# Output products of the first two token tiles moved from the output projection into the end of the recurrence, in PSUM banks shared by both phases

## The chip, the core and the metric

The kernel runs on one core of a Trainium2 chip. The metric is the device time of one execution, in microseconds. Three executions of the kernel before took 1579.11, 1580.27 and 1586.65 us (median 1580.27).

## The reference

One layer of a hybrid network over a prompt of 1024 tokens and 64 sampled tokens (8 sequences of 8), in float32. A projection of the normalized input feeds three mixers: a recurrence over time (RWKV-7, 4 heads of 64), a gated MLP, and stick-breaking attention (8 heads of 64). Their outputs, 256 + 256 + 512 columns, are joined, projected and added to the input; a norm and a router for 16 experts in 4 groups follow, and then the experts. What matters here is the end of the recurrence and the step behind it:

```python
def rwkv_step(S, inp):
    r, dec, k, v, a_vec, b_vec = inp
    Sa = jnp.einsum('bhij,bhj->bhi', S, a_vec)
    S = S * dec[:, :, None, :] + Sa[..., None] * b_vec[:, :, None, :] + v[..., None] * k[:, :, None, :]
    y = jnp.einsum('bhij,bhj->bhi', S, r)
    return S, y
...
    mixed = jnp.concatenate([y_rwkv, y_gmlp, y_sb], axis=-1) @ lw['w_out']
    x = x + gate1 * mixed
    h2 = rms_norm(x, lw['norm2_g']) * (1.0 + scale2) + shift2
    moe = hier_moe(h2.reshape(B * T, D_MODEL), lw['router_g_w'], lw['router_g_b'], lw['router_e_w'],
...
```

## The kernel before

The kernel is written by hand, engine by engine: each phase is a block with one program per engine, and semaphores order them. A phase ends with a barrier of all engines (`Phase.__exit__`, line 105 in the trace), behind which the next phase's programs start; its tiles in SBUF and PSUM are given back there. The tokens stand in nine tiles: eight of 128 prompt rows and one of the 64 sampled rows. `mT` holds the mixers' outputs with features on the partitions (8 chunks `k` of 128 features by 1088 tokens), and `w_out` the output weights, 1024 x 1024, loaded early in the recurrence's phase (line 942).

**The recurrence** (`rwkv_chunks`, names `rc_`) goes in nine turns: turn 0 the sampled rows, turn n token tile n - 1, in two chunks of 64 tokens. Its matmuls are 64 x 64 by 64 and all are issued by `mm` (line 957). Turn n builds the chunk matrices of tile n - 1 while the state is carried through tile n - 2 (`of_u`, `without_u`, `with_u`, for each chunk) and the tile before that is normalized: `mean_of` and `square_sum_of` on TensorE, `norm_steps` on VectorE (center, two reciprocals, scale, gate) and `square_of`, `root_of`, `affine_of` on ScalarE; six steps for each turn, counted by the semaphore `normed`, the last of which writes the gated rows into `mT[:, 0:2]`. Behind the nine turns stands the last part: the state through the last tile, the normalization of the last two tiles, and the turning of the final state. All eight PSUM banks are the phase's own: 0 the first matrices and X, 1 the second ones and W, 2 U, 3 the state's change, 4 y, 5 and 6 the powers, 7 the inverse and the sums.

**The output projection** (`out_project`, names `op_`) starts by issuing its loads: the modulation rows (gate, gain, shift), the first two tiles of x, the router's weights (line 2254 and 2255, behind POOL's clearing of `wr`), the rest of x; POOL issues 24 small loads of the sampled rows' modulation. POOL also copies the token rows of each tile from `mT` into `m_t`, two buffers, because TensorE's loop reaches the tiles by a register (`stage`, line 2278). TensorE makes a tile's product in two halves of 512 columns (`product`, line 2298; eight matmuls of 128 x 128 by 512, which the profile shows as two records each), into one of two pairs of banks (`ps_o`). VectorE (`norm`) waits for the router's and the modulation's loads before anything else (line 2425), then for each tile: gate times product (2452), add to x (2454), ScalarE's squares and root, scale (2462) and shift (2465) to `op_h`. TensorE turns `op_h` (`turn`, 2319), ScalarE keeps it, TensorE multiplies it by the router weights by groups (`route`, 2330), ScalarE keeps that, and TensorE adds the groups (`add`, 2339); VectorE keeps the logits (2470). VectorE's order is norm(0), norm(1), logits(0), norm(2), logits(1) and so on to norm(8), logits(7), logits(8); logits(n) waits for add(n).

TensorE's order before: product(0), product(1); then for n = 0 to 5: turn(n), add(n - 1), product(n + 2) half 0, route(n), product(n + 2) half 1; then turn(6), add(5), the sampled rows' product (line 2310), route(6); turn(7), add(6), route(7); turn(8), add(7), route(8), add(8). A product of tile n + 2 waits until the product of tile n is gated, since it writes the same banks.

The experts' phase starts with the routing of all tokens on VectorE, behind the barrier.

Of the kernel before, what the change touches and what calls it, by code (L numbers as in the profile page):

```python
# [16 lines left out]
ALU = mybir.AluOpType  # L17
# [3 lines left out]
P = 128  # L21
D = 1024
KT = D // P
# [60 lines left out]
def wait_apart(eng, sem, value, passed):  # L84


    eng.wait_ge(sem, value)
    eng.sem_inc(passed, 1)

# [784 lines left out]
def rwkv_chunks(nc, T, keep):  # L874
# [14 lines left out]
    with Phase(nc, "rc") as ph:  # L889
# [17 lines left out]
        bank = [ph.ps(f"bank{x_}", [P, 512]) for x_ in range(8)]  # L907
# [22 lines left out]
        with nc.Block() as block:  # L930
# [24 lines left out]
            def _(pe):  # L955
# [243 lines left out]
                square_sum_of(TURNS - 1)  # L1199
# [1020 lines left out]
def out_project(nc, T, keep, mod_rows, h2_rows):  # L2220
# [4 lines left out]
    with Phase(nc, "op") as ph:  # L2225
        w, w_loaded = keep["w_out"], keep["w_out_loaded"]
# [7 lines left out]
        m_t = ph.sb("m_t", [P, 2, KT, P])  # L2234
# [3 lines left out]
        ps_o, ps_h, ps_l = ph.ps("ps_o", [P, 2, D]), ph.ps("ps_h", [P, KT, P]), ph.ps("ps_l", [P, 512])  # L2238
        ps_r = ph.ps("ps_r", [P, 512])
        names = ("gate_loaded mod_s_loaded r_loaded mod_loaded gains staged product_done gated_done x1_done sq_done ms_done rt_done rstd_done "  # L2240
# [4 lines left out]
        with nc.Block() as block:  # L2245
# [24 lines left out]
            @block.gpsimd  # L2270
            def _(pool):
                nc.gpsimd.memset(wr[:, :, :], 0.0).then_inc(s["padded"], 1)
                pool.sem_inc(s["product_done"], 2)

                def stage(n, u, r):
                    m = rows_of(n)
                    pool.wait_ge(s["product_done"], n + 1)
                    nc.gpsimd.tensor_copy(m_t[:, u, :, 0:m], mT[:, :, bass.ds(n * P, m)]).then_inc(s["staged"], 1)  # L2278

                each(pool, 2, stage)  # L2280
                for what, dst in ((2, gate), (4, gain), (3, shift)):
                    load_mod_sampled(pool, dst["s"], mod_rows, what, s["mod_s_loaded"])
                with pool.Fori(1, NT // 2) as i:
                    for u in range(2):
                        stage(i * 2 + u, u, i)
                stage(NT, NT % 2, NT // 2)

            @block.tensor
            def _(pe):

                def product(n, u, half):
                    m, lo = rows_of(n), half * 512
                    if half == 0:
                        pe.wait_ge(s["staged"], n + 1)
                        pe.wait_ge(s["gated_done"], n + 1)
                    pe.wait_ge(w_loaded[half], 16)
                    for k in range(KT):
                        last = nc.tensor.matmul(ps_o[0:m, u, lo:lo + 512], m_t[:, u, k, 0:m], w[:, k, lo:lo + 512],  # L2298
                                                start=(k == 0), stop=(k == KT - 1))
                    if half:  # L2300
                        last.then_inc(s["product_done"], 1)

                def product_sampled(n, u):

                    pe.wait_ge(s["staged"], n + 1)
                    pe.wait_ge(s["gated_done"], n + 1)
                    for k in range(KT):
                        for half in range(2):
                            rows, at = slice(half * NS, half * NS + NS), slice(half * 512, half * 512 + 512)
                            last = nc.tensor.matmul(ps_o[rows, u, at], m_t[:, u, k, 0:NS], w[:, k, at],  # L2310
# [30 lines left out]
                def both(n, u, r, first=False, sampled=False):  # L2341

                    turn(n, u)
                    if not first:
                        add(n - 1)
                    if sampled:
                        product_sampled(n + 2, u)
                        route(n, u)
                        return
                    product(n + 2, u, 0)  # L2350
                    route(n, u)
                    product(n + 2, u, 1)

                for n in range(2):
                    product(n, n, 0)
                    product(n, n, 1)
                pe.wait_ge(s["r_padded"], 1)
                both(0, 0, 0, first=True)
                both(1, 1, 0)
                with pe.Fori(1, (NT - 2) // 2) as i:  # L2360
                    both(i * 2, 0, i)
                    both(i * 2 + 1, 1, i)
                both(NT - 2, 0, 0, sampled=True)
                for n in (NT - 1, NT):
                    turn(n, n % 2)
                    add(n - 1)
                    route(n, n % 2)
# [46 lines left out]
            def _(dve):  # L2414
# [19 lines left out]
                def norm(n, u, r):  # L2434
# [8 lines left out]
                    dve.wait_ge(s["product_done"], n + 3)  # L2443
                    if after_two(n):
                        dve.wait_ge(x_loaded[1], 32)
                    if group == "s":
                        for half in range(2):
                            at = slice(half * 512, half * 512 + 512)
                            last = nc.vector.tensor_tensor(gated[0:m, u, at], ps_o[half * NS:half * NS + NS, u, at], gate[group][0:m, at], ALU.mult)
                        last.then_inc(s["gated_done"], 1)  # L2450
                    else:
                        nc.vector.tensor_tensor(gated[0:m, u, :], ps_o[0:m, u, :], gate[group][0:m, :], ALU.mult).then_inc(s["gated_done"], 1)
# [553 lines left out]
def build(nc, T, scratch):  # L3006
# [4 lines left out]
    with Phase(nc, "all") as whole:  # L3011
# [8 lines left out]
        with Phase(nc, "rwkv") as rw:  # L3020
# [4 lines left out]
            with Phase(nc, "kv") as kv:  # L3025
# [13 lines left out]
                sampled_attention(nc, T, keep)  # L3039
            rwkv_chunks(nc, T, keep)  # L3040
# [7 lines left out]
        out_project(nc, T, keep, mod_rows, h2_rows)  # L3048
        experts(nc, T, keep, mod_rows, h2_rows, slot_rows)
# [49 lines left out]
```

## Time and profile before

| | us |
|---|---|
| median of three executions | 1580.27 |
| the profiled execution | 1573.23 |
| its span, first to last instruction | 1571.5 |
| recurrence's phase | 828.4 to 1025.3 |
| of it, behind the nine turns | 1008.7 to 1025.3 |
| output projection's phase | 1026.4 to 1173.5 |
| experts and the rest | 1174.4 to 1571.5 |

Times in the profile count from the span's start. Matmul records are pipelined and their ends are modelled, so the distance between two starts on TensorE is the better measure of what a group of matmuls takes. The granted clock is 1.00 at 2.4 GHz and 0.50 at 1.2 GHz. An instruction's idle time and the one that released it stand in brackets at the end of a line of the timeline.

### The profile page before, as it was taken

To read this page: it belongs to the slowest core of one execution; us is meant where nothing else is said; L and a number is where in the kernel's file an instruction comes from. 1 tells how busy PE (TensorE), PEld (TensorE's weight loads), DVE (VectorE), ACT (ScalarE), POOL (GpSimd) and SP (SyncE) were. 2 spreads that over 40 slices of the span, in tenths; PEclk is the share of its full clock that TensorE was granted. 3 is DMA by queue.
4 is the path that set the end of the run, shared out by engine and by line. 5 is a ranking of instruction groups with operands and counts; after the bars stand their busy time and mean duration, and the time that the engine had idled before them with its cause. 6 is when DMAs were issued, how large, how long until landed. Compare 5 with 4: busy or idle time off the path is not lost. (4 is left out here: it accounts for less than half of the span.)

```text
span 1571.5 us, 29011 instructions
## 1 busy us (share of the span) xinstructions
PE 1343.4 (85%) x10641; PEld 774.5 (49%) x10641; DVE 624.0 (40%) x1214; ACT 424.9 (27%) x860; POOL 131.9 (8%) x338
## 2 busy tenths in 40 slices
PE   5999799989999999957877999789962999999945
PEld 3554455445353535335546888634432555555522
DVE  4202427613626272733333455523344222222217
ACT  3101134113636372723331233201120111111113
POOL 0100110000101010100000000040000111010031
PEclk9999899999999999969997999989985999999978
DMA  9202032721010100066743000080003658846775
GB/s 363 73 0 74 21 93 94 270 83 42 1 41 1 41 1 15 1 215 231 244 167 122 16 4 4 5 233 37 34 34 153 242 199 310 300 161 239 270 247 198
DMA packets 87505, 191.66 MB, mean 122 GB/s; under 512 B 17995, under 2 KB 41042, under 8 KB 77811
## 3 DMA queue, kind: packets, MB, share of 16 engines
q1 hardware_dynamic: 74004, 158.09, 28.9%
q0 software_dynamic: 6256, 20.71, 3.9%
q10 hardware_dynamic: 7152, 11.55, 2.3%
q8 instruction: 66, 1.08, 0.3%
q14 instruction: 27, 0.22, 0.0%
HBM read 163.01 MB, written 27.31 MB: 121 GB/s over the span
## 5 line engine op out<-in xcount | busy, mean ns | idle before, releaser
L2671 PE MATMUL ex_ps_g<-all_mT,ex_xt 128*64 128x256 f32 x1344 | 157.3, 388 | 16.9 <-DMA all_mT<-in_exp_wu 15.5
L2671 PEld LDWEIGHTS ex_ps_g<-all_mT,ex_xt 128*64 128x64 f32 x1344 | 97.6, 139 | 64.2 <-issue 12.6
L1692 PE MATMUL at_ps_z<-all_hT,mix_v_g 128*128 128x363 f32 (+1 forms) x384 | 122.3, 477 | 4.4 <-PEq L105 4.4
L2298 PE MATMUL op_ps_o<-all_hT,op_m_t 128*128 128x512 f32 x256 | 116.1, 609 | 7.6 <-POOL op_m_t L2278 7.6
L577 PE MATMUL rp_ps<-all_hT,rp_w 128*128 128x384 f32 (+1 forms) x336 | 109.0, 480 | 8.3 <-DMA rp_w<-in_w_in 8.3
L1841 DVE TENSOR_SCALAR at_zc<-at_ps_z,at_bias 128x512 f32<-128x512 f32 (+3 forms) x96 | 54.5, 613 | 136.2 <-PE at_ps_z L1708 135.4
L1692 PEld LDWEIGHTS at_ps_z<-all_hT,mix_v_g 128*128 128x128 f32 x384 | 73.6, 193 | 51.8 <-issue 11.1
L341 PE MATMUL fr_big<-all_mT,all_hT 128*128 128x256 f32 (+3 forms) x288 | 94.9, 493 | 3.0 <-DVE all_hT L394 3.0
L577 PEld LDWEIGHTS rp_ps<-all_hT,rp_w 128*128 128x128 f32 x336 | 63.5, 193 | 55.1 <-issue 11.7
L2688 PE MATMUL ex_ps_y<-all_hT,ex_hid_T 128*64 128x512 f32 x336 | 80.5, 599 | 2.0 <-issue 1.2
L2298 PEld LDWEIGHTS op_ps_o<-all_hT,op_m_t 128*128 128x128 f32 x256 | 48.7, 194 | 66.0 <-issue 58.0
L2865 DVE COPY ex_hid<-ex_ps_g 64x256 f32<-64x256 f32 x42 | 17.9, 427 | 144.8 <-PE ex_ps_g L2671 144.8
L341 PEld LDWEIGHTS fr_big<-all_mT,all_hT 128*128 128x128 f32 (+1 forms) x288 | 54.0, 188 | 43.3 <-issue 38.2
L1735 PE MATMUL at_ps_z<-at_sp,all_neg_from 128*128 128x512 f32 (+3 forms) x192 | 74.8, 512 | 0.0
L1801 ACT ACTIVATE at_A<-at_ps_z,at_bias 128x512 f32<-128x512 f32 (+3 forms) x96 | 54.5, 580 | 42.7 <-PE at_ps_z L1735 42.2
L2725 ACT ACTIVATE ex_hid<-ex_ps_g 64x256 f32<-64x256 f32 x42 | 15.9, 378 | 175.1 <-PE ex_ps_g L2671 175.1
L1994 PE MATMUL sa_ps_t<-all_ident,all_hT 128*128 128x128 f32 x256 | 42.8, 322 | 17.4 <-DMA all_hT<-in_cache_k 11.3
L1849 DVE SCALAR_TENSOR_TENSOR at_sp<-at_ps_z,at_bias,at_zc 128x512 f32<-128x512 f32 (+3 forms) x96 | 55.4, 610 | 4.7 <-ACT at_zc L1794 4.6
L1708 PE MATMUL at_ps_z<-at_qk 64*128 64x512 f32 (+3 forms) x192 | 42.9, 530 | 10.9 <-ACT at_k_tok L1824 5.2
L1735 PEld LDWEIGHTS at_ps_z<-at_sp,all_neg_from 128*128 128x128 f32 x192 | 31.3, 189 | 41.9 <-issue 38.4
L1794 ACT ACTIVATE at_zc<-at_zc 128x512 f32<-128x512 f32 (+3 forms) x96 | 50.2, 523 | 3.0
L1994 PEld LDWEIGHTS sa_ps_t<-all_ident,all_hT 128*128 128x128 f32 x256 | 33.2, 163 | 32.6 <-issue 20.8
(478 smaller groups left out, 2032.5 us busy)
## 6 DMA issues: line engine op xcount, KB each, us to landing
all_mT<-in_exp_wg SPq DMA_DIRECT2D x17, 1024.0 KB, 4.9
all_mT<-in_exp_wu SPq DMA_DIRECT2D x17, 1024.0 KB, 8.0
all_hT<-in_exp_wd SPq DMA_DIRECT2D x17, 1024.0 KB, 8.0
all_hT<-in_cache_k SPq DMA_DIRECT2D x64, 256.0 KB, 4.2
sa_v<-in_cache_v SPq DMA_DIRECT2D x64, 256.0 KB, 5.0
slot_rows<-ex_y ACTq DMA_DIRECT2D x84, 128.0 KB, 5.4
mix_v_g<-in_w_mod SPq DMA_DIRECT2D x8, 1024.0 KB, 5.1
rp_w_mod<-in_w_mod SPq DMA_DIRECT2D x8, 1024.0 KB, 5.7
```

The lines of the kernel that those rows point to most:

```text
L341: last = nc.tensor.matmul(big[0:m, n % 2, col:col + hi - lo], hT[:, k, n * P:n * P + m], wv[:, k, lo:hi], start=(k == 0), stop=(k == KT - 1))
L577: last = nc.tensor.matmul(ps[:, i % SLOTS, 0:hi - lo], w[:, n % 2, k, :], hT[:, k, lo:hi], start=(k == 0), stop=(k == KT - 1))
L1692: last = nc.tensor.matmul(third(x_, c), w[:, x_, k, :], hT[:, k, lo:hi], start=(k == 0), stop=(k == KT - 1))
L1735: nc.tensor.matmul(z_of(b), neg_from[:, :], sp_[:, b % BUF, cols(b)], start=False, stop=True, skip_group_check=True).then_inc(g["cum_done" ...
L1794: nc.scalar.activation(z, z, ACT.Ln, bias=1.0).then_inc(g["ln_done"], 1)
L1801: nc.scalar.activation(A[:, b % BUF, cols(b)], z_of(b), ACT.Exp, bias=bias[:, head:head + 1]).then_inc(g["a_done"], 1)
L1841: nc.vector.tensor_scalar(zc[:, b % BUF, cols(b)], z_of(b), bias[:, head:head + 1], CLIP, ALU.add, ALU.min).then_inc(g["z_clipped"], 1)
L1849: nc.vector.scalar_tensor_tensor(sp_[:, b % BUF, cols(b)], z_of(b), bias[:, head:head + 1], zc[:, b % BUF, cols(b)], ALU.add, ALU.max).the ...
L1994: last = nc.tensor.transpose(ps_t[:, n % 2, f * P:(f + 1) * P], k[:, u, n, f * P:(f + 1) * P], ident[:, :])
L2298: last = nc.tensor.matmul(ps_o[0:m, u, lo:lo + 512], m_t[:, u, k, 0:m], w[:, k, lo:lo + 512], start=(k == 0), stop=(k == KT - 1))
L2671: final = nc.tensor.matmul(ps_g[rows, u, 0:DE], xt[:, k, HALVES[u]], w1[:, u, x_, k, :], start=(k == 0), stop=(k == KT - 1))
L2688: final = nc.tensor.matmul(ps_y[rows, u, :], hid_T[:, k, :], wd[:, u, k, x_ * (D // 2):(x_ + 1) * (D // 2)], start=(k == 0), stop=(k == FK ...
```

## The change

All eight banks become one PSUM tile, `keep["banks"]`, that lives through both phases. The product of tile n goes to banks 0 and 1 for an even n and to 5 and 6 for an odd one; the projection's transposes take banks 2 and 3, its logits 4 and 7. In the recurrence's last part TensorE makes the products of tile 0 in four pieces and those of tile 1 in two, between the steps that are there, each first piece behind waits for the weights, for the tile's normalized rows and for the last readers of the banks. In the projection these two products are gone, TensorE's loop is written out, and its matmuls read `mT` in place, so POOL's copies and their semaphore go. The first half of a later tile's product, and the sampled rows' product, now stand ahead of `turn` and `add`. No load is moved.

```diff
+def out_banks(keep, u):
+    at = (0, 5)[u]
+    return keep["banks"][:, at:at + 2, :].rearrange("p b c -> p (b c)")
+def out_product(nc, keep, n, half, ks):
+    m, lo = rows_of(n), half * 512
+    for k in ks:
+        last = nc.tensor.matmul(out_banks(keep, n % 2)[0:m, lo:lo + 512], keep["mT"][:, k, n * P:n * P + m],
+                                keep["w_out"][:, k, lo:lo + 512], start=(k == 0), stop=(k == KT - 1), skip_group_check=True)
+    return last
...
@@ rwkv_chunks, TensorE
-                state_of(TURNS - 1, 0)
-                mean_of(TURNS - 2)
-                state_of(TURNS - 1, 1)
-                square_sum_of(TURNS - 2)
-                state_of(TURNS - 1, 2)
-                mean_of(TURNS - 1)
+                def projected(n, half, ks=range(KT)):
+                    if ks[0] == 0:
+                        pe.wait_ge(keep["w_out_loaded"][half], 16)
+                        pe.wait_ge(g["normed"], STEPS_OF_NORM * (n + 2))
+                        if n == 0:
+                            pe.wait_ge(g["x_kept"], TURNS)
+                            pe.wait_ge(g["w_kept"], TURNS)
+                        else:
+                            pe.wait_ge(g["l_kept"], squarings[TURNS] + TURNS)
+                            pe.wait_ge(g["n_kept"], squarings[TURNS])
+                    out_product(nc, keep, n, half, ks)
+                n = TURNS - 1
+                of_u(n, 0)
+                without_u(n, 0)
+                projected(0, 0, range(0, 4))
+                with_u(n, 0)
+                mean_of(n - 1)
+                projected(0, 0, range(4, KT))
+                of_u(n, 1)
+                without_u(n, 1)
+                projected(0, 1, range(0, 4))
+                with_u(n, 1)
+                square_sum_of(n - 1)
+                projected(0, 1, range(4, KT))
+                mean_of(n)
                 pe.wait_ge(g["s_kept"], 2 * (TURNS - 1) + 1)
                 for f in range(2):
                     last = by_head(ones(2)[:, f, :], S[:, 0, f, :], I2)
                 last.then_inc(g["prompt_turned"], 1)
-                square_sum_of(TURNS - 1)
+                projected(1, 0)
+                square_sum_of(n)
+                projected(1, 1)
...
@@ out_project, GpSimd: pool.sem_inc(s["product_done"], 2), stage() and its calls go
...
@@ out_project, TensorE
-                for n in range(2):
-                    product(n, n, 0)
-                    product(n, n, 1)
-                pe.wait_ge(s["r_padded"], 1)
-                both(0, 0, 0, first=True)
-                both(1, 1, 0)
-                with pe.Fori(1, (NT - 2) // 2) as i:
-                    both(i * 2, 0, i)
-                    both(i * 2 + 1, 1, i)
-                both(NT - 2, 0, 0, sampled=True)
-                for n in (NT - 1, NT):
-                    turn(n, n % 2)
-                    add(n - 1)
-                    route(n, n % 2)
+                pe.sem_inc(s["product_done"], 2)
+                pe.wait_ge(s["r_padded"], 1)
+                for n in range(NT + 1):
+                    u = n % 2
+                    if n + 2 < NT:
+                        product(n + 2, 0)
+                    elif n + 2 == NT:
+                        product_sampled()
+                    turn(n, u)
+                    if n:
+                        add(n - 1)
+                    if n + 2 < NT:
+                        product(n + 2, 1)
+                    route(n, u)
                 add(NT)
...
@@ out_project, VectorE: the norm of tile n waits for product_done n + 1 (was n + 3)
```

## Rows read from the trace of the kernel before

**Rows 1.** The page: busy us of each engine, its share, instructions.

```profile
PE 1343.4 (85%) x10641; PEld 774.5 (49%) x10641; DVE 624.0 (40%) x1214; ACT 424.9 (27%) x860; POOL 131.9 (8%) x338
```

**Rows 2.** Windows; columns: stretch, length, each engine's busy time (records), clock, DMA share, GB/s.

```profile
990.00:1000.00 10.00, 10.00 (x331) 10.00 (x329) 4.69 (x14) 2.83 (x8) 0.00 (x0) 1.00 0.02 5
...
1008.70:1025.30 16.60, 6.57 (x152) 5.79 (x152) 8.78 (x18) 4.13 (x11) 0.00 (x0) 0.74 0.03 5
...
1026.44:1027.91 1.47, 0.00 (x1) 0.00 (x1) 0.38 (x2) 0.00 (x0) 1.40 (x3) 0.50 0.29 56
...
1027.91:1034.00 6.09, 6.09 (x8) 2.58 (x9) 0.00 (x0) 0.00 (x0) 6.08 (x11) 0.51 0.99 313
...
1034.00:1047.27 13.27, 13.27 (x33) 5.86 (x32) 1.23 (x2) 0.00 (x0) 8.34 (x16) 1.00 0.98 238
...
1073.78:1089.38 15.60, 15.60 (x59) 7.42 (x58) 5.46 (x7) 2.65 (x5) 1.04 (x1) 1.00 0.09 35
```

**Rows 3.** Timeline of the recurrence's last part: start, length, engine, line.

```profile
1008.78 0.45 PE L957 MATMUL rc_bank<-rc_X,rc_inv 64*64 64x64 f32 x8 [0.58 <-ACT rc_W L1204]
...
1019.21 1.12 PE L957 MATMUL rc_bank<-rc_sq,all_head_ones 64*64 64x128 f32 x8 [4.46 <-ACT rc_sq L1212]
...
1024.83 0.42 DVE L1319 TENSOR_TENSOR all_mT<-rwkv_R,rwkv_g 128x256 f32<-128x256 f32 x1
```

**Rows 4.** Timeline of the projection's start, loads to the first norm.

```profile
1026.44 0.35 SPq L165 DMA_DIRECT2D op_gate_p<-mod_rows  x1
...
1026.82 2.01 POOL L2278 COPY op_m_t<-all_mT 128x1024 f32<-128x1024 f32 x2
...
1046.01 1.23 DVE L2425 SCALAR_TENSOR_TENSOR op_gain_p<-op_gain_p,op_g 128x1024 f32<-128x1024 f32 x1 [18.65 <-DMA op_wr<-in_router_e_w]
...
1047.27 1.23 DVE L2452 TENSOR_TENSOR op_gated<-op_ps_o,op_gate_p 128x1024 f32<-128x1024 f32 x1
...
1052.91 1.22 DVE L2465 TENSOR_TENSOR op_h<-op_h,op_shift_p 128x1024 f32<-128x1024 f32 x1
```

**Rows 5.** Timeline of TensorE in the projection's first period.

```profile
1027.91 30.65 PE L2298 MATMUL op_ps_o<-all_hT,op_m_t 128*128 128x512 f32 x64 [7.58 <-POOL op_m_t L2278]
...
1058.40 1.04 PE L2319 MATMUL op_ps_h<-all_ident,op_h 128*128 128x128 f32 x8
...
1059.27 7.03 PE L2298 MATMUL op_ps_o<-all_hT,op_m_t 128*128 128x512 f32 x16
...
1066.23 0.64 PE L2330 MATMUL op_ps_r<-op_ht,op_wr 128*32 128x128 f32 x16
...
1066.81 7.13 PE L2298 MATMUL op_ps_o<-all_hT,op_m_t 128*128 128x512 f32 x16
...
1073.78 1.04 PE L2319 MATMUL op_ps_h<-all_ident,op_h 128*128 128x128 f32 x8
```

**Rows 6.** Timeline of the projection's end, tile 6's transposes to the next phase.

```profile
1151.80 1.04 PE L2319 MATMUL op_ps_h<-all_ident,op_h 128*128 128x128 f32 x8
...
1152.67 0.30 PE L2339 MATMUL op_ps_l<-op_add_groups,op_by_group 128*128 128x20 f32 x2
...
1152.90 7.09 PE L2310 MATMUL op_ps_o<-all_hT,op_m_t 128*64 128x512 f32 x32
...
1153.12 0.18 DVE L2470 TENSOR_TENSOR all_logits<-op_ps_l,op_br 128x20 f32 x1 [8.26 <-PE op_ps_l L2339]
...
1153.38 1.23 DVE L2452 TENSOR_TENSOR op_gated<-op_ps_o,op_gate_p 128x1024 f32<-128x1024 f32 x1
...
1159.91 0.64 PE L2330 MATMUL op_ps_r<-op_ht,op_wr 128*32 128x128 f32 x16
...
1170.12 1.11 PE L2319 MATMUL op_ps_h<-all_ident,op_h 64*128 64x64 f32 x8 [6.78 <-DVE op_h L2465]
...
1171.17 0.61 PE L2339 MATMUL op_ps_l<-op_add_groups,op_by_group 128*128 128x20 f32 x2
...
1173.36 0.17 DVE L2470 TENSOR_TENSOR all_logits<-op_ps_l,op_br 64x20 f32<-64x20 f32 x1 [1.37 <-PE op_ps_l L2339]
```

More of the change, by code:

```diff
@@ L906, in rwkv_chunks @@
         S_out, S_out_prompt = UVm, U_s
-        bank = [ph.ps(f"bank{x_}", [P, 512]) for x_ in range(8)]
+        bank = [keep["banks"][:, x_, :] for x_ in range(8)]
         def pairs(b):
@@ L2237, in out_project @@
         ss, ms, rt, rstd = (ph.sb(x_, [P, 2]) for x_ in ("ss", "ms", "rt", "rstd"))
[L2238 to L2240 removed]
+        ps_h = keep["banks"][:, 2:4, :].rearrange("p b c -> p (b c)").rearrange("p (k t) -> p k t", k=KT)
+        ps_l, ps_r = keep["banks"][:, 4, :], keep["banks"][:, 7, :]
+        names = ("gate_loaded mod_s_loaded r_loaded mod_loaded gains product_done gated_done x1_done sq_done ms_done rt_done rstd_done "
                  "scaled h2_done turned ht_kept padded r_padded in_groups groups_kept routed logits_kept")
@@ L2272, in _, with product, product_sampled @@
                 nc.gpsimd.memset(wr[:, :, :], 0.0).then_inc(s["padded"], 1)
[L2273 to L2280, printed above, removed]
                 for what, dst in ((2, gate), (4, gain), (3, shift)):
                     load_mod_sampled(pool, dst["s"], mod_rows, what, s["mod_s_loaded"])
[L2283 to L2286, printed above, removed]
             @block.tensor
             def _(pe):
-                def product(n, u, half):
-                    m, lo = rows_of(n), half * 512
+                def product(n, half):
                     if half == 0:
-                        pe.wait_ge(s["staged"], n + 1)
                         pe.wait_ge(s["gated_done"], n + 1)
[L2296 to L2299, printed above, removed]
+                    last = out_product(nc, keep, n, half, range(KT))
                     if half:
                         last.then_inc(s["product_done"], 1)
-                def product_sampled(n, u):
-                    pe.wait_ge(s["staged"], n + 1)
-                    pe.wait_ge(s["gated_done"], n + 1)
+                def product_sampled():
+                    pe.wait_ge(s["gated_done"], NT + 1)
                     for k in range(KT):
@@ L2309, in product_sampled @@
                             rows, at = slice(half * NS, half * NS + NS), slice(half * 512, half * 512 + 512)
-                            last = nc.tensor.matmul(ps_o[rows, u, at], m_t[:, u, k, 0:NS], w[:, k, at],
+                            last = nc.tensor.matmul(out_banks(keep, NT % 2)[rows, at], mT[:, k, SEQ:TOK], w[:, k, at],
                                                     start=(k == 0), stop=(k == KT - 1))
@@ L3039, in build @@
                 sampled_attention(nc, T, keep)
+            products = Phase(nc, "oc")
+            keep["banks"] = products.ps("banks", [P, 8, 512])
             rwkv_chunks(nc, T, keep)
@@ L3048, in build @@
         out_project(nc, T, keep, mod_rows, h2_rows)
+        products.__exit__()
         experts(nc, T, keep, mod_rows, h2_rows, slot_rows)
```

17 lines of the change are left out of this document (4 added, 13 removed).

## The prediction, made before the changed kernel ran

> **What bounds the kernel now.** I read the page first: TensorE is busy 85% of the span and no other engine reaches half of that [rows 1]. That says little about this edit, which touches two adjoining stages, the end of the recurrence and the output projection, so I cut that stretch into windows and then read the order of its instructions.
>
> In the recurrence's last part TensorE is not the bound. Between 1008.70 and 1025.30 us it is busy 6.57 of 16.60 us, and the granted clock falls from 1.00 to 0.50 while it waits [rows 2]. What ends last there is the chain of the last normalization, VectorE and ScalarE in turn, whose last instruction ends at 1024.83 + 0.42 = 1025.25 [rows 3]. The next phase's first DMAs, POOL and ScalarE work start 1.19 us later, at 1026.44, all at once [rows 3, 4]: a barrier stands between, and not one load of the projection is issued before it.
>
> In the projection TensorE has work without a break from 1027.91 on: 64 records for the first two tiles until 1058.40, then a regular period of 15.60 us per tile [rows 2, 5]. Under those first 30 us lies something that the kernel needs as much as the products: VectorE can do nothing with a tile until the loads have landed. It sat idle 18.65 us and was released at 1046.01 by the router weights [rows 4], while the DMA engines were busy 0.98 or more throughout [rows 2]. So the first two tiles' products cover a load phase of some 20 us. After the last product, VectorE bounds: from the logits of tile 5 (1153.12) to those of the sampled rows (1173.36) it is one chain through the two last norms [rows 6], and the experts' phase begins with VectorE's work on all logits.
>
> **The change part by part.**
>
> *Products moved into the recurrence.* A half of a tile is 16 records. It takes 1066.23 - 1059.27 = 6.96 us at full clock, with the change of shape at its start [rows 5]. Four halves are 27.8 us; two of them are cut in two pieces, which I count 0.1 us each (6.96 less 16 records at 0.429, which is 27.4 / 64; the 27.4 is the stretch 1027.91 to 1058.40 less the half-clock loss below): 28.0 us. The waits added to TensorE's queue don't hold it: the W copies are what released its first matmul at 1008.78 [rows 3], their weights are loaded early in the phase, and tiles 0 and 1 are normalized turns earlier. What is queued behind each piece on TensorE are with_u, the sums and the state's transpose, so VectorE and ScalarE get those later: by TensorE's order the normalization of tile 6 waits for 16 + 8 records, and the last square sums for all but one half of the products.
>
> So the part becomes TensorE's. Its own work there: the profile's busy time says 6.57 us, of which about 0.5 is the half clock of the last sums (1.12 us long), so at most 6.1 [rows 2, 3]. The records overlap, though: in the stretch 990 to 1000, without a gap, 331 records took 10.00 us, 30.2 ns each, and 152 of them would be 4.6 us [rows 2]. I take 5.4 us, the middle. The Trainium skill says the same of the measure ("Trainium Kernel Development and Optimization", Performance Expectations): matmul busy time is a bad metric, since matmuls are pipelined. By the busy time TensorE would end 0.7 us later than I say, by that rule 0.8 us earlier.
>
> TensorE then runs without a break from 1008.78: 5.4 + 28.0 = 33.4 us, to 1042.2. The normalization ends before that: from the last square sums to its end were 1025.25 - 1019.21 = 6.0 us [rows 3], and in the new order a half tile of 6.96 us follows those sums. The phase ends at 1042.2 instead of 1025.25: **+16.9 us** (16.1 to 17.6). Only 28.0 - 16.9 = 11 us of the products find room.
>
> *First two products gone from the projection.* What is late next is the loads. Nothing of their issue changes but POOL's: its two staging copies (2.01 us, [rows 4]) go, so its 24 small loads start 2 us sooner. They share engines that are busy 0.29 until 1027.91 and 0.99 after [rows 2]; I count nothing and allow 1 us both ways. So, from the phase's start at 1026.44, tile 0's products are gated at 1047.27 + 1.23, which is +22.1 us [rows 4], and only then may the product of tile 2 start, since it writes the same banks. TensorE has idled 22 us by then and starts at half clock, as at 1027.91, where 6.09 us ran at 0.51 [rows 2]: +3.0 us. Then: tile 2 half 0 6.96 + 3.0, to 32.0; transposes of tile 0 0.87 (1058.40 to 1059.27), to 32.9 (its rows are normalized at 1054.13, that is 27.7); half 1, 6.97, to 39.9; routing 0.58, to 40.5 [rows 4, 5]. Five periods of 15.60 (same work in another order), to 118.5 [rows 2].
>
> The Trainium skill's Best Practices (the same page) ask to overlap DMA with compute, and that speaks against this edit: here the compute that covered the loads is moved ahead of them. The trace bears it out by the 18.65 us that VectorE alone waits.
>
> *The new order in a period.* Before, a period is transposes, adding of the last tile's logits, half, routing, half; now the first half comes ahead of the transposes. In the steady periods this costs nothing: VectorE's work on a tile is 5.46 us of 15.60 [rows 2], and the next tile's norm, which it can only start after the logits of the tile before the last, begins some 9 us after its product (routing 0.58, half 6.96, transposes and adding some 1.3) where it was 1.5, and at 6.9 us of length still ends 7 us before its transposes. At the end it does cost. Iteration 6 makes the sampled rows' product, 1159.91 - 1152.90 = 7.01 us [rows 6], and this now stands ahead of the transposes and the adding of tile 5's logits, for which VectorE waits before it starts the norm of tile 7. So: 118.5 + 7.0 + 1.3 (1151.80 to 1153.12, [rows 6]) = 126.8 us from the phase's start to tile 5's logits. Before it was 1153.12 - 1026.44 = 126.7. **+0.1 us**: the 6.9 us that TensorE's queue gains by fewer products (22.1 + 3.0 us of waiting and half clock in place of 32.0 us) are given back at the tail.
>
> *After that* the chain on VectorE is as before, with one thing more. TensorE has nothing to do for some 6 us before the transposes of tile 7; before they came right behind its routing. It waited 6.78 us before the sampled rows' transposes and the two records behind them then took 0.61 us where they take 0.30 [rows 6], so I add a doubled 0.9 us: **+0.9 us** (0 to 1.1).
>
> *The rest* costs nothing or is off the path: POOL's seven later copies, which lay beside TensorE's periods, the unrolled loop (the straight-line code of the first two tiles ran without a gap while the DMA engines were full [rows 2, 5]), and mT read in place, rows of 128 as before.
>
> Sum: 16.9 + 0.1 + 0.9 = **+17.9 us**. The profiled execution took 1573.23 us with a span of 1571.5, so it should become 1591.1. The runs before have a median of 1580.27, 7 us above the profiled one; the difference should carry over: **1598.2 us**.
>
> **The rivals.**
> *Late product without a price* (the tail's order). If something else than tile 5's logits held the norm of tile 7, the 6.9 us would stay gained: +11, 1591. For it: TensorE's queue does end earlier. Against it: tile 5's logits end at 1153.30 and gating starts at 1153.38, though tile 7's product had been done since 1151.80 [rows 6].
> *The barrier does not wait for TensorE*, the other side: not slower. If the loads could start when VectorE and ScalarE are done, with TensorE still working on its products, they would land as before, and TensorE, done at 1042.2, would only wait for the gating at 1048.5: +0.1 + 0.9, 1581, within 0.5%. Its place is the phase's end, its price the whole 16.9 us, and it decides if the loads are issued before TensorE's last record. Against it: everything in the trace starts together after 1025.25, TensorE's own queue included [rows 3, 4]. A gain above that needs loads that land sooner still, and no part of the edit does that.
> *Small and large matmuls in turn cost more*, or the clock doesn't stay up. The pieces follow 64-row matmuls, a change that the trace doesn't show; the nearest is routing to product, 0.58 us for 16 small records [rows 5], which hides no more than a few tenths. A microsecond at each of eight such changes would make it +26, 1606. The products at half clock would be far beyond; against it, the clock is 1.00 until TensorE starves [rows 2].
>
> **How the numbers follow.** The forecast, with the bounds of its terms (16.1 to 17.6; loads 1 us both ways; tail 0 to 1.1), is +15 to +20: 0.80. The price-free tail: 0.07. The barrier: 0.05. Above +21: 0.08. About 0.5% (8 us) is what a measurement of this kernel can tell from no change. Slower by more than that are the forecast, the tail's rival and the upper one, less a little: 0.93. Same: 0.05. Faster, by something that none of these names: 0.02. The range takes in the tail's rival below, and above the forecast's bound of +20 with some of the 7.5 us that the runs before lie apart: 1590 to 1604.
>
> **What would show it.** In the changed profile: TensorE without a gap from about 1008.8 to 1042 at clock 1.00, its last record there about 2 us behind VectorE's; the projection's first DMA near 1043; VectorE idle some 18 us until the router weights, and TensorE idle 22 us with it; the sampled rows' product ahead of tile 6's transposes, and VectorE waiting for tile 5's logits behind it; a TensorE gap before tile 7's transposes. It would be wrong if the projection's DMAs are issued before TensorE's last record, if the loads land in clearly less than 19 us, or if the recurrence's part takes much more or less than 33 us.

## The result, and the profile after

The changed kernel takes 1601.14 us (median of four executions; 1598.82 to 1604.46), the kernel before 1579.69 us (also of four) on the same chip. The ratio is 1.0125, 95% interval 1.0098 to 1.0152: slower by 1.25%. The profiled execution took 1598.82 us with a span of 1597.1 (before 1573.23 and 1571.5).

The page's first part says almost nothing, as before [rows 1]: the same work is done, only POOL's nine copies are gone.

```profile
PE 1343.3 (84%) x10641; PEld 772.9 (48%) x10641; DVE 623.9 (39%) x1214; ACT 424.8 (27%) x860; POOL 124.7 (8%) x329
```

The stretch that the edit touches shows the loss. I cut it at instructions that both kernels have. **A** runs from the first matmul of the recurrence's last part to the projection's first DMA, **B** from there to the logits of tile 5, **C** from those to the sampled rows' logits.

| us | A | B | C | sum |
|---|---|---|---|---|
| before [rows 3, 4, 6] | 17.66 | 126.68 | 20.24 | 164.58 |
| after | 35.80 | 125.50 | 21.05 | 182.35 |
| difference | +18.14 | -1.18 | +0.81 | +17.77 |
| forecast | +16.9 | +0.1 | +0.9 | +17.9 |

**A.** Windows of the kernel after (stretch, length, busy time and records of PE, PEld, DVE, ACT, POOL, clock, DMA share, GB/s): the recurrence's last part, the wait behind it, and the first records of tile 2's product.

```profile
1013.52:1048.20 34.68, 34.68 (x216) 17.07 (x216) 8.86 (x18) 4.15 (x11) 0.00 (x0) 1.00 0.02 3
1049.32:1070.38 21.06, 0.00 (x1) 0.03 (x1) 2.93 (x5) 0.00 (x0) 12.81 (x25) 0.56 0.88 268
1070.38:1076.40 6.02, 6.02 (x8) 2.61 (x9) 3.94 (x5) 1.35 (x3) 0.00 (x0) 0.55 1.03 344
```

The part that held TensorE 6.57 of 16.60 us [rows 2] now holds it all of 34.68 us at clock 1.00. Then TensorE has nothing for 21 us while the DMA engines are 0.88 busy, and its next records run at clock 0.55. The timeline (start, length, engine, line; in brackets the idle time and its releaser) shows what stands in whose way.

```profile
1013.52 0.45 PE L972 MATMUL oc_banks<-rc_X,rc_inv 64*64 64x64 f32 x8 [0.57 <-ACT rc_W L1242]
...
1014.83 3.70 PE L101 MATMUL oc_banks<-all_hT,all_mT 128*128 128x512 f32 x8
...
1018.46 0.33 PE L972 MATMUL oc_banks<-rc_U,rc_tok 64*64 64x64 f32 x4
...
1019.19 0.29 DVE L1368 TENSOR_TENSOR rc_S_sum<-rc_S,oc_banks 128x128 f32<-128x128 f32 x1 [4.59 <-PE oc_banks L972]
...
1033.58 7.13 PE L101 MATMUL oc_banks<-all_hT,all_mT 128*128 128x512 f32 x16
...
1040.65 0.65 PE L972 MATMUL oc_banks<-rc_sq,all_head_ones 64*64 64x128 f32 x8
...
1041.23 7.13 PE L101 MATMUL oc_banks<-all_hT,all_mT 128*128 128x512 f32 x16
...
1045.80 0.42 DVE L1357 TENSOR_TENSOR all_mT<-rwkv_R,rwkv_g 128x256 f32<-128x256 f32 x1
...
1049.32 0.35 SPq L180 DMA_DIRECT2D op_gate_p<-mod_rows  x1
```

The piece of eight records at 1014.83 holds back the state's update, for which VectorE waits 4.59 us. The last square sums come 27.1 us after the part's first matmul (1040.65 - 1013.52); before it was 10.4 (1019.21 - 1008.78, [rows 3]). VectorE's last instruction ends at 1046.22 and TensorE's last record at about 1048.2 (16 records of 0.43 us from 1041.23, with the change of shape at their start; by the profile's modelled end it is 1041.23 + 7.13 = 1048.36). Not one DMA of the projection is issued before that.

**B and C.** The kernel after, the projection's start and end.

```profile
1067.75 1.22 DVE L2431 SCALAR_TENSOR_TENSOR op_gain_p<-op_gain_p,op_g 128x1024 f32<-128x1024 f32 x1 [17.53 <-DMA op_wr<-in_router_e_w]
...
1070.38 9.79 PE L101 MATMUL oc_banks<-all_hT,all_mT 128*128 128x512 f32 x16 [22.01 <-DVE op_gated L2458]
...
1080.00 1.04 PE L2338 MATMUL oc_banks<-all_ident,op_h 128*128 128x128 f32 x8
...
1166.43 7.09 PE L2329 MATMUL oc_banks<-all_hT,all_mT 128*64 128x512 f32 x32
...
1173.45 1.09 PE L2338 MATMUL oc_banks<-all_ident,op_h 128*128 128x128 f32 x8
...
1174.82 0.18 DVE L2476 TENSOR_TENSOR all_logits<-oc_banks,op_br 128x20 f32 x1 [8.36 <-PE oc_banks L2358]
...
1182.00 1.97 PE L2338 MATMUL oc_banks<-all_ident,op_h 128*128 128x128 f32 x8 [5.70 <-DVE op_h L2471]
...
1195.87 0.17 DVE L2476 TENSOR_TENSOR all_logits<-oc_banks,op_br 64x20 f32<-64x20 f32 x1 [1.37 <-PE oc_banks L2358]
```

VectorE is released by the router weights again, 18.43 us behind the first DMA (before 19.57, [rows 4]); TensorE has been idle 22.01 us when it starts tile 2, 21.06 us behind the first DMA. At the end the sampled rows' product stands ahead of tile 6's transposes and the adding behind them, for which VectorE waits 8.36 us, as it did before (8.26, [rows 6]): with less to do, TensorE's queue is no earlier where it counts.

**The rest of the span** I do not count to the change. It is 1571.5 - 164.58 = 1406.9 us in the profile of before, 1414.7 in that of after, and between 1412.6 and 1426.4 in those of the eight experiments below, in no order of their edits. Of the 7.8 us between the first two, 4.7 stand ahead of the last part (1013.52 against 1008.78) and 3.1 behind C. The experiments reach the last part between 1008.49 (e6) and 1021.90 us (e8); one with the same shared banks (e5) does so at 1008.81, so the banks do not cost those 4.7 us. What makes the rest differ from execution to execution stays open, and the profile of before simply has the shortest. So the stages above are read to tenths of a microsecond, the whole time by its interval only; the profiles' 25.6 us and the medians' 21.5 are, as I read them, the stages' 17.8 and that scatter.

The whole times follow the stages only roughly. In e2, e5 and e7 the stages' difference to before (+15.2, -10.2 and +9.4 us) lies about 1 us outside the interval of the whole time's difference (+16.4 to +29.1, -9.0 to -2.1, +10.4 to +19.3), each time below it. Each stage is read in one execution, before's too; a few microseconds outside the stages, or between one execution and another, are not explained.

### The profile page after: what moved, and what is told of

Same layout as the page of the kernel before. It is cut to its first block and busy times, and to the rows that moved or that the text cites. A ratio compares the mean times of both kernels' runs of the same rounds, so it can differ in the third digit from the quotient of the medians.

```text
span 1597.1 us, 28970 instructions
## 1 busy us (share of the span) xinstructions
PE 1343.3 (84%) x10641; PEld 772.9 (48%) x10641; DVE 623.9 (39%) x1214; ACT 424.8 (27%) x860; POOL 124.7 (8%) x329
## 5 line engine op out<-in xcount | busy, mean ns | idle before, releaser
L101 PE MATMUL oc_banks<-all_hT,all_mT 128*128 128x512 f32 x256 | 117.1, 610 | 22.0 <-DVE op_gated L2458 22.0
L1730 PEld LDWEIGHTS at_ps_z<-all_hT,mix_v_g 128*128 128x128 f32 x384 | 73.3, 193 | 51.5 <-issue 10.6
L101 PEld LDWEIGHTS oc_banks<-all_hT,all_mT 128*128 128x128 f32 x256 | 48.2, 194 | 78.8 <-issue 78.6
L2871 DVE COPY ex_hid<-ex_ps_g 64x256 f32<-64x256 f32 x42 | 17.9, 427 | 146.9 <-PE ex_ps_g L2677 146.9
L2032 PE MATMUL sa_ps_t<-all_ident,all_hT 128*128 128x128 f32 x256 | 43.1, 323 | 17.9 <-DMA all_hT<-in_cache_k 11.8
```

Source lines behind the costliest of these rows:

```text
L101: last = nc.tensor.matmul(out_banks(keep, n % 2)[0:m, lo:lo + 512], keep["mT"][:, k, n * P:n * P + m], keep["w_out"][:, k, lo:lo + 512], s ...
L1730: last = nc.tensor.matmul(third(x_, c), w[:, x_, k, :], hT[:, k, lo:hi], start=(k == 0), stop=(k == KT - 1))
L2032: last = nc.tensor.transpose(ps_t[:, n % 2, f * P:(f + 1) * P], k[:, u, n, f * P:(f + 1) * P], ident[:, :])
```

## The experiments

My theory: (1) the pieces turn the last part into TensorE's, since they stand ahead of the chain, and the barrier behind it keeps the loads from starting; (2) most of what the projection saves by it is taken by the loads' wait; (3) what TensorE's queue would still save is lost at the tail, where the sampled rows' product stands ahead of the transposes.

**e1: the sampled rows' product back behind the transposes** (step 3 alone).

```diff
                     if n + 2 < NT:
                         product(n + 2, 0)
-                    elif n + 2 == NT:
-                        product_sampled()
                     turn(n, u)
                     if n:
                         add(n - 1)
                     if n + 2 < NT:
                         product(n + 2, 1)
+                    elif n + 2 == NT:
+                        product_sampled()
```

> The changed kernel, with one thing of the new order undone: in iteration 6 the transposes of tile 6 and the adding of tile 5's logits stand ahead of the sampled rows' product again. I read three stretches of the profile: A, from the last part's first matmul to the projection's first DMA (17.7 us before, 35.8 changed); B, from there to tile 5's logits (126.7, 125.5); C, from there to the sampled rows' logits (20.2, 21.1). Theory (the product of the sampled rows holds up VectorE's norm of tile 7, and TensorE's idle time behind it costs the clock): A 35.8, B 118.5 (7.0 less), C 20.3 (0.8 less), in all 7.8 us less than the changed kernel, about +10 us against before. Rival (the tail's order has no price): B and C as in the changed kernel.

Measured: A 35.80, B 118.94, C 20.26; 1591.05 us, ratio to before 1.0069 (1.0050 to 1.0088). The tail of e1's timeline:

```profile
1171.36 1.09 PE L2338 MATMUL oc_banks<-all_ident,op_h 128*128 128x128 f32 x8
...
1172.52 7.09 PE L2329 MATMUL oc_banks<-all_hT,all_mT 128*64 128x512 f32 x32
1172.73 0.18 DVE L2476 TENSOR_TENSOR all_logits<-oc_banks,op_br 128x20 f32 x1 [1.43 <-PE oc_banks L2358]
...
1180.11 1.09 PE L2338 MATMUL oc_banks<-all_ident,op_h 128*128 128x128 f32 x8
```

VectorE's wait for tile 5's logits is 1.43 us instead of 8.36, B is 6.56 us shorter, and tile 7's transposes follow TensorE's work in 1.09 us instead of 1.97 behind an idle time, which is C's 0.79. Shown: this place in the order costs 7.35 us in the changed kernel, or 7.7 when one counts that e1's VectorE was released 0.33 us later behind the first DMA (18.76 us against 18.43).

**e2: the router's weights and biases loaded in the recurrence** (is it they that VectorE waits for?).

```diff
@@ rwkv_chunks, SyncE, behind the loads of w_out (POOL clears keep["wr"] in the same phase)
+                sp.wait_ge(keep["padded"], 1)
+                sp.dma_start(wr[:, :, 0:NGR], T["router_g_w"].rearrange("(k p) n -> p k n", p=P)).then_inc(keep["router_loaded"], 16)
+                sp.dma_start(wr[:, :, NGR:NL], T["router_e_w"].rearrange("(k p) n -> p k n", p=P)).then_inc(keep["router_loaded"], 16)
...
@@ out_project, SyncE
-                sp.wait_ge(s["padded"], 1)
-                sp.dma_start(wr[:, :, 0:NGR], T["router_g_w"].rearrange("(k p) n -> p k n", p=P)).then_inc(s["r_loaded"], 16)
-                sp.dma_start(wr[:, :, NGR:NL], T["router_e_w"].rearrange("(k p) n -> p k n", p=P)).then_inc(s["r_loaded"], 16)
```

> The changed kernel, with the router's weights and bias loaded (and their tile cleared) in the recurrence's phase, where the DMA engines are nearly idle; all else stays. Theory (TensorE's wait at the projection's start is the wait for these loads, whose many small pieces come last): A 35.8; VectorE is released some 13 us after the projection's first DMA instead of 18.4 (an estimate: what is left, 3.8 MB, at the 313 GB/s of that stretch before), B 120 (4 to 7 less), C 21; in all about 5 us less than the changed kernel. Rival (another load lands as late, or the wait is for something else): nothing changes.

Measured: A 35.80, B 122.92, C 21.05. The size is a miss: B is 2.6 us shorter, not 5.5. E2's timeline, projection's start:

```profile
1053.53 0.35 SPq L180 DMA_DIRECT2D op_gate_p<-mod_rows  x1
...
1054.90 0.61 SPq L180 DMA_DIRECT2D op_shift_p<-mod_rows  x1
1055.56 0.46 SPq L2300 DMA_DIRECT2D all_x<-in_x_prompt  x1
...
1069.69 1.22 DVE L2436 SCALAR_TENSOR_TENSOR op_gain_p<-op_gain_p,op_g 128x1024 f32<-128x1024 f32 x1 [15.25 <-DMA op_shift_p<-mod_rows]
```

VectorE is released at 16.16 us instead of 18.43, now by the modulation's shift, which the changed kernel issues just ahead of the router weights. So the router weights were the last load that it waited for, but they are not the whole load phase. The edit does one thing more, which my estimate of 13 us left out: it also brings the rest of x forward. The changed kernel's SyncE takes 7.53 us to issue the router's expert weights and comes to that load, 3072 KB, only 10.57 us behind the first DMA:

```profile
1052.32 7.53 SPq L2292 DMA_DIRECT2D op_wr<-in_router_e_w  x1
...
1059.89 4.92 SPq L2293 DMA_DIRECT2D all_x<-in_x_prompt  x1
```

In e2 it is issued 2.03 us behind the first DMA (1055.56), and from there to VectorE's release the DMA engines are full, with a share of 1.04. The 3.8 MB of the estimate are without it: they are the sum of four loads of 512 KB, 1024 KB of x and POOL's 24 loads of 32 KB. When the modulation's rows land in the changed kernel, where that load starts later, is not shown. The whole time (1601.54 us, ratio 1.0144, 1.0104 to 1.0184) can't show 2.6 us.

**e3: the products back at the projection's start**, the recurrence's own steps in their old order; shared banks, straight-line loop, `mT` read in place and the new tail stay (steps 1 and 2).

```diff
@@ rwkv_chunks, TensorE: all projected(...) go, with_u(n, 1) behind square_sum_of(n - 1) as before
@@ out_project, TensorE
-                pe.sem_inc(s["product_done"], 2)
+                out_product(nc, keep, 0, 0, range(KT))
+                out_product(nc, keep, 0, 1, range(KT)).then_inc(s["product_done"], 1)
+                out_product(nc, keep, 1, 0, range(KT))
+                out_product(nc, keep, 1, 1, range(KT)).then_inc(s["product_done"], 1)
```

> The changed kernel, with the four halves of the first two tiles' products taken out of the recurrence and put at the start of the projection again, ahead of its loop; shared banks, in-place reads, written-out loop and the new order stay. Theory (28 us of products in a part that has room for 11 cost 18 us there, and behind the loads they cost only what sticks out): A 17.7; B 132.8 (64 records from a half-clock start to 31, then 7.0 + 0.9 + 7.0 + 0.6, five periods of 15.6, 7.0 and 1.4); C 21.1; in all 171.5, which is 11 us less than the changed kernel and 7 more than before. Rival (the shared banks, the reads in place or the written-out loop cost it): A near 17.7, but B and C so much longer that the sum stays near the changed kernel's 182.4.

Measured: A 17.68, B 131.03 (1.8 less than expected), C 21.05, sum 169.76; 1588.62 us, ratio 1.0059 (1.0027 to 1.0091). The cuts of A and B in e3's timeline:

```profile
1009.40 0.45 PE L972 MATMUL oc_banks<-rc_X,rc_inv 64*64 64x64 f32 x8 [0.57 <-ACT rc_W L1236]
...
1027.08 0.35 SPq L180 DMA_DIRECT2D op_gate_p<-mod_rows  x1
...
1158.11 0.18 DVE L2473 TENSOR_TENSOR all_logits<-oc_banks,op_br 128x20 f32 x1 [8.36 <-PE oc_banks L2352]
```

A is that of before to 0.02 us, so shared banks cost nothing there, and all 18.1 us of A are the pieces. B grows by 5.53 us: that much of the 18.1 the projection had got back.

**e4: e3 with e1's order**, that is, the change without its two moves; the diffs are those of e3 and e1.

> Both of these undone: the first two tiles' products back at the projection's start, and the sampled rows' product behind the adding of tile 5's logits. What stays of the change is the shared banks, the reads in place without POOL's copies, the written-out loop, and the first halves ahead of the transposes in the other iterations. Theory (the whole loss lies in the two things undone): A 17.7, B 125.7 (1 us less than before, since TensorE doesn't wait for POOL's first copy), C 20.3: in all 163.7 against 164.6 before, no difference that can be measured. Rival (something of what stays costs time): longer than before by some us, in B.

Measured: A 18.99, B 124.98, C 20.26, sum 164.23; 1578.81 us, ratio 0.9980 (0.9959 to 1.0000): no difference that a measurement can tell. The 1.3 us in A are a clock that was not granted. The window of the same instructions in e3:

```profile
1009.40:1013.03 3.63, 3.59 (x106) 3.46 (x108) 1.50 (x5) 0.42 (x1) 0.00 (x0) 1.00 0.02 5
```

And in e4:

```profile
1015.34:1018.97 3.63, 3.63 (x67) 3.63 (x69) 0.87 (x3) 0.00 (x0) 0.00 (x0) 0.56 0.02 5
```

In the same 3.63 us 106 records at clock 1.00 and 67 at 0.56, and the two kernels' recurrences are the same code. B is 1.7 us below that of before: without POOL's copies the projection's first matmul follows the first DMA after 0.04 us instead of 1.47 [rows 4, 5]. So the change's two moves make its whole loss, and its other parts are worth a microsecond or two. In the sums of the stages, taking back the products alone is worth 12.6 us (182.35 - 169.76), the order alone 7.35, and both 18.1, or 19.4 without the clock's 1.3.

The second group asks whether products can be placed in that part at all, and what decides.

**e7: only tile 0's four pieces stay in the recurrence**, tile 1's halves stand at the projection's start. If what mattered were the number of records against TensorE's idle time (10 us before), 14.5 us of products would cost little; if what mattered were who waits behind each piece, they would cost most of their length.

```diff
-                projected(1, 0)
                 square_sum_of(n)
-                projected(1, 1)
@@ out_project, TensorE
-                pe.sem_inc(s["product_done"], 2)
+                pe.sem_inc(s["product_done"], 1)
+                out_product(nc, keep, 1, 0, range(KT))
+                out_product(nc, keep, 1, 1, range(KT)).then_inc(s["product_done"], 1)
```

> The changed kernel with one size changed: only tile 0's product stays in the recurrence, in its four pieces; tile 1's two halves stand at the projection's start. Theory (pieces ahead of with_u and the sums delay the normalization's chain, so even products that would fit TensorE's idle time lengthen the part): A 28.7 (the last square sums wait for the chain at 21.5, then 6.0 and the barrier), 11 us more than before for 14.5 us of products; B 123; C 21.1; in all 172.7. Rival (only TensorE's sum counts, some 6 us of its own and 14.5 of products): A 21.6, B 123, in all 165.7.

Measured: A 28.27, B 124.65 (expected 123), C 21.06, sum 173.98; 1595.34 us, ratio 1.0094 (1.0066 to 1.0122). E7's timeline:

```profile
1011.11 0.45 PE L972 MATMUL oc_banks<-rc_X,rc_inv 64*64 64x64 f32 x8 [0.57 <-ACT rc_W L1240]
...
1032.62 0.65 PE L972 MATMUL oc_banks<-rc_sq,all_head_ones 64*64 64x128 f32 x8 [1.37 <-ACT rc_sq L1248]
...
1039.38 0.35 SPq L180 DMA_DIRECT2D op_gate_p<-mod_rows  x1
...
1039.57 15.77 PE L101 MATMUL oc_banks<-all_hT,all_mT 128*128 128x512 f32 x32 [6.30 <-PEq L120]
```

The 14.5 us of products cost 10.6 us in A. The last square sums come 21.5 us after the first matmul instead of 10.4, and the chain that follows them ends the part, with TensorE idle 6.30 us at its end. Most of the idle time that the products were to fill is still there, behind them.

**e5: e4 with 20 records where TensorE waits for the chain**: four chunks of tile 0's first half ahead of the last square sums, which wait for VectorE and ScalarE in any case, the other four and two of the second half behind them, under the last normalization. The other 44 records stand at the projection's start.

```diff
@@ rwkv_chunks, TensorE, against e4
                 last.then_inc(g["prompt_turned"], 1)
+                projected(0, 0, range(0, 4))
                 square_sum_of(n)
+                projected(0, 0, range(4, KT))
+                projected(0, 1, range(0, 2))
@@ out_project, TensorE, against e4
-                out_product(nc, keep, 0, 0, range(KT))
-                out_product(nc, keep, 0, 1, range(KT)).then_inc(s["product_done"], 1)
+                out_product(nc, keep, 0, 1, range(2, KT)).then_inc(s["product_done"], 1)
```

> Products only where TensorE stands still without holding up the normalization: 8 records of tile 0's first half between the state's transpose and the last square sums, its other 8 and 4 of the second half behind those sums; the other 44 records at the projection's start. Tile 5's logits ahead of the sampled rows' product, as in e1. Theory (the idea of the change pays where the products fit the holes, 4.5 us and 5.6 us long, and what remains lies under the loads): A 17.7 as before (TensorE done with 12 records, 5.2 us, before VectorE and ScalarE are); B 116 (44 records to 19.4, gating of tile 0 at 21.1 is what ends last, then 7.0 + 0.9 + 7.0 + 0.6, five periods, 1.4); C 20.3; in all 154 against 164.6 before, 0.7% faster. Rival (pieces between the recurrence's steps delay them wherever they stand, or TensorE's clock is low there): A some 5 us longer, and the sum 159 or more.

Measured: A 17.38, B 116.79, C 20.25, sum 154.42; 1576.0 us, ratio 0.9965 (0.9943 to 0.9987). E5's timeline:

```profile
1014.71 3.70 PE L101 MATMUL oc_banks<-all_hT,all_mT 128*128 128x512 f32 x8
...
1019.24 0.65 PE L972 MATMUL oc_banks<-rc_sq,all_head_ones 64*64 64x128 f32 x8 [0.83 <-ACT rc_sq L1247]
...
1019.82 5.42 PE L101 MATMUL oc_banks<-all_hT,all_mT 128*128 128x512 f32 x12
...
1024.39 0.42 DVE L1354 TENSOR_TENSOR all_mT<-rwkv_R,rwkv_g 128x256 f32<-128x256 f32 x1
...
1026.19 0.35 SPq L180 DMA_DIRECT2D op_gate_p<-mod_rows  x1
...
1026.23 19.12 PE L101 MATMUL oc_banks<-all_hT,all_mT 128*128 128x512 f32 x44 [0.99 <-PEq L120]
...
1045.51 1.23 DVE L2430 SCALAR_TENSOR_TENSOR op_gain_p<-op_gain_p,op_g 128x1024 f32<-128x1024 f32 x1 [18.41 <-DMA op_wr<-in_router_e_w]
...
1048.14 7.11 PE L101 MATMUL oc_banks<-all_hT,all_mT 128*128 128x512 f32 x16 [2.79 <-DVE op_gated L2457]
```

The last square sums come 10.43 us after the first matmul (1008.81), as before, so 20 records cost A nothing, and the clock stays up behind them: the last square sums take 0.65 us where they took 1.12 [rows 3], and the 44 records of the projection take 19.12 us at clock 1.00, 0.43 each, where before the first eight took 6.09 us [rows 2]. The waits are full with that: I had expected TensorE to be done before VectorE, but its last record ends at 1019.82 + 5.42 = 1025.24, VectorE's last instruction at 1024.81. The loads are covered but for the 2.79 us at the end. Of the 10.2 us that the stages save, the whole time shows 5.4 (2.1 to 9.0).

**e6: e5 with e2's edit, e8: e4 with e2's edit.** When the loads are covered, is an earlier release worth anything? E4 and e5 differ in this: in e4 TensorE has products until after the release, in e5 they run out 2.79 us before it may go on.

> e5 with the router's weights and bias loaded in the recurrence's phase, as in e2. Theory (in e5 the loads end last at the projection's start, by less than 2 us): VectorE released 16.2 us after the first DMA as in e2, so TensorE's 44 records, done at 19.4, end last; B 114.3, in all 152.3, 12 us less than before. Rival (the loads are not what e5 waits for): as e5.

> e4 (first two products at the projection's start, sampled rows' product late) with the router's weights and bias loaded in the recurrence's phase. Theory (loads that lie under the products cost nothing, so their landing sooner brings nothing): VectorE released near 16 us instead of 18.7, B 125.0 as in e4. Rival (the loads end last there too): B 2 to 3 us less.

Measured: e6 A 17.39, B 113.76, C 20.26, sum 151.41; 1572.08 us, ratio 0.9941 (0.9917 to 0.9964), the lowest median of all, though its interval overlaps that of e5. e8 A 17.67, B 124.42, C 20.26; it has one execution, which took 1590.43 us, 11.6 above e4's median, and reached the last part 13.1 us later than before, so only its stages are read. In e6's timeline TensorE goes from tile 1's product into tile 2's without a break, since VectorE is released 16.14 us after the first DMA:

```profile
1025.93 25.99 PE L101 MATMUL oc_banks<-all_hT,all_mT 128*128 128x512 f32 x60 [1.00 <-PEq L120]
...
1042.02 1.23 DVE L2435 SCALAR_TENSOR_TENSOR op_gain_p<-op_gain_p,op_g 128x1024 f32<-128x1024 f32 x1 [15.22 <-DMA op_shift_p<-mod_rows]
```

The same edit is worth 3.03 us of B in e6 and 0.56 in e8, though it brings VectorE's release forward in both (by 3.18 us in e6, 2.17 in e8). And e8's 0.56 is not the loads': TensorE's first 80 records, which run without a break, are shorter by 0.57 us, and e3 and e4, whose loads are the same, differ by as much and more (36.33 and 37.22 us). E4's records:

```profile
1034.37 37.22 PE L101 MATMUL oc_banks<-all_hT,all_mT 128*128 128x512 f32 x80 [6.16 <-PEq L120]
```

And e8's:

```profile
1039.62 36.65 PE L101 MATMUL oc_banks<-all_hT,all_mT 128*128 128x512 f32 x80 [6.16 <-PEq L120]
```

So a wait of VectorE costs only where TensorE has nothing left to cover it.

## Why the prediction was right

| step | forecast | measured |
|---|---|---|
| last part, TensorE without a gap at clock 1.00 | 33.4 us | 34.68 |
| of it the products | 28.0 | 28.56 |
| of it the recurrence's own work | 5.4 (4.6 to 6.1) | 6.12 |
| TensorE's end behind VectorE's | about 2 us | 2.0 |
| router weights behind the first DMA | 19.57 | 18.43 |
| TensorE's idle time | 22, from the first DMA | 21.06 from there; 22.01 from its last record |
| tile 2's first half at half clock | 9.96 | 9.62 |
| tile 5's logits, B | 126.8 | 125.50 |
| tail's clock | +0.9 | +0.81 |

- *The last part becomes TensorE's.* Right, but the forecast was 1.2 us too small. The pieces take 3.63 us each by their starts (forecast 3.58), the two halves 7.07 and about 6.97: 28.56 us. The larger part of the miss is the recurrence's own work, where I took the middle of two measures. By the starts of the timeline it is 1.31 + 1.05 + 1.32 + 1.05 + 0.81 + 0.58 = 6.12 us. The busy time of before, less the half clock, gave 6.1; the 30.2 ns of a record in a dense stretch gave 4.6. The sentence of the Trainium skill that I leaned on ("Trainium Kernel Development and Optimization", Performance Expectations) calls matmul busy time a bad metric for how close a kernel is to roofline, because matmuls are pipelined. It does not say which of the two measures gives the length of a group, and the 0.8 us that I gave "by that rule" come from the 30.2 ns alone. For groups of a few short matmuls between long ones the busy time was the better size here, 6.1 for 6.12 us.
- *The barrier.* Right: its rival needed loads before TensorE's last record, and the first DMA is at 1049.32, about 1 us behind that record and 3.1 us behind VectorE's last instruction. E3 puts the 18.1 us on the pieces.
- *The loads are late next.* Right; 1.1 us sooner than counted. Of the 1.3 us by which B was shorter than forecast, 1.0 is this and 0.3 the half clock, which cost 2.7 us and not 3.0. That TensorE's idle time came out as 22.01 us is luck: I had counted it from the first DMA. I had left POOL's earlier small loads at nothing, 1 us both ways; the copies are gone and POOL issues earlier. That this is the cause is not shown: in the six profiles of kernels without the copies that issue these loads as the changed kernel does, VectorE is released between 18.43 and 19.32 us behind the first DMA (after 18.43, e4 18.64, e1 18.76, e7 18.85, e3 19.21, e5 19.32). All are below the 19.57 of before, but they lie apart by nearly as much as the 1.1 us. And the DMA engines were not at 0.98 or more "throughout": the first 1.47 us show 0.29 [rows 2].
- *The tail gives back TensorE's lead.* Right: e1's 7.35 us stand against the rival that gave it no price. The steady periods kept their 15.60 us, so the new order costs nothing there.
- *Switches between small and large matmuls.* The rival at a microsecond each fell: a piece takes 0.05 us more than forecast.
- *The whole.* +17.9 forecast for the stages, +17.77 measured, but A's +1.2 and B's -1.3 cancel, which is luck. The profiled execution was to take 1591.1 us and took 1598.82, 7.7 more, which its rest makes up; the median came 2.9 us above the forecast, which is within the scatter of the rest, so how near it lies is in part chance too.
- *What I did not see.* I read "11 us of the products find room" as a matter of TensorE's sum. E7 and e5 show that it is one of place: 14.5 us of pieces, which stand ahead of links of the chain, cost 10.6 us, and 8.6 us where TensorE waits for the chain cost nothing.

## What to carry to other kernels

Idle time of an in-order engine inside a dependent chain is not free room: work put ahead of the chain's links delays the chain by most of its length (e7: 14.5 us of products, the last square sums 11.1 us later), and the work that was free stood where the engine already waited for another one (e5). Before moving compute out of a phase, see what it covers there: here the moved products were the cover of a 20 us load phase that a barrier kept from starting earlier, and the Trainium skill's advice to overlap DMA with compute ("Trainium Kernel Development and Optimization", Best Practices) held: in the changed kernel TensorE stands idle for 21 us at a DMA share of 0.88. When a queue gets shorter, look at the last instruction that someone waits for; e1's two moved lines were worth 7.35 us.

## What the runs showed of the hardware that I had not expected

- The granted clock can fall in the middle of a stream of short matmuls in one execution and not in another: 0.56 in e4, 1.00 in e3 for the same code, 1.3 us of A. In both, TensorE's waits in the 10 us ahead were of at most 1 us. What decides it stays open.
- The clock behind a wait: after 22.01 us of idle time the next eight records ran at 0.55, and after 5.70 us eight transposes took 1.97 us instead of 1.09, but after 0.99 us (e5) and 1.00 us (e6) the next records ran at 0.43 us each, which is full clock. E4's fall shows that the wait alone does not tell.
- Taking the load that released VectorE out of a burst brought the release forward by 2.2 to 3.2 us only (e2, e6, e8). It also brought a load of 3072 KB forward by 8.5 us (e2), so what the first alone is worth is not shown.
- Issuing one load of 64 KB, the router's expert weights, held SyncE's queue for 6.85 (before) to 8.09 us (e1), and the loads behind it in that queue were issued that much later.
